# One transformer block on one core: the first modulation vectors loaded in 8 KB rows and halved between two engines, and four smaller moves around the expert stage

## The diff under test

- The 8 MB of w_ada for the first two vectors come as eight units of 128 rows x 8 KB (each row holds both vectors) in place of eight units with 4 KB rows. VectorE takes the even units as before; for the odd units TensorE multiplies by a matrix `cols` whose columns all repeat one entry of silu(c), into the same four banks.
- GpSimd issues the 16 loads of the position-bias table only once the last of these units has landed, and the two broadcasts of b_gate later still, after the rotary key.
- gates times b2 leaves the front; it is added in the combination of the last pair but one, and `out_acc` is cleared instead.
- VectorE, not GpSimd, makes the first selection matrix; the first two bias rows of GpSimd come ahead of the wait for the router's tables.
- The high and low parts of the tokens and of b1 are made earlier in the front.
- Norm roots 2, 3 and 4 are made on GpSimd by a power of -0.5.

```diff
-    units = [("ada", v, u, "dve") for v in (0, 1) for u in range(4)]
+    units = [("ada01", k, "pe" if k % 2 else "dve") for k in range(KD)]
...
+            if n == "ada01":
+                return w_ada[0].rearrange("(p k) n -> p k n", k=KD)[:, name[1]:name[1] + 1, 0:2 * D], 1, 2 * D
...
# GpSimd
             rpb = na_rpb[0]
+            arrived(pool, "ada01", KD - 1)
...
-            for tt in range(TT):
-                pool.dma_start(gates[:, tt, :], b_gate.to_broadcast([P, 2 * D])).then_inc(bgate_in, 16)
             pool.wait_ge(con_in, 32)
...
+            for tt in range(TT):
+                pool.dma_start(gates[:, tt, :], b_gate.to_broadcast([P, 2 * D])).then_inc(bgate_in, 16)
             for tt in range(TT):
                 drained(pool, "uq", tt, 1)
...
+            def inverse_root(g, src):
+                pool.tensor_scalar(st[:, 92:94], src, EPS, None, ALU.add).then_inc(eps_added, 1)
+                pool.wait_ge(eps_added, g - 1)
+                pool.tensor_tensor(st[:, 56 + 4 * g:58 + 4 * g], st[:, 92:94], minus_half[:], ALU.pow).then_inc(rstd, 1)
+                pool.wait_ge(rstd, g + 1)
...
+            pool.memset(out_acc[:], 0.0).then_inc(acc_clear, 1)
...
                 if r == 0:
+                    bias_row(0, 0)
+                    bias_row(1, 1)
                     pool.wait_ge(tabs_made, 1)
# ScalarE
-            for tt in range(TT):
+            for tt in range(TT):
+                act.wait_ge(h2_made, tt + 1)
+                act.activation(xs_hi[:, tt], h[:, tt, :].rearrange("p (q k) -> p k q", k=KD), ACT.Copy).then_inc(xhi_made, 1)
                 b = take(act, "act", "h2T", tt, 0)
...
-            for tt in range(TT):
-                for half in range(2):
-                    b = take(act, "act", "b2", tt, half)
-                    act.activation(out_acc[:, tt, half * BANK:(half + 1) * BANK], b[:], ACT.Copy).then_inc(out_act, 1)
# VectorE
+            odd = st[:, 16:24].rearrange("p (k two) -> p k two", two=2)[:, :, 1:2]
+            dve.tensor_copy(cols[:], odd.to_broadcast([P, KD // 2, P])).then_inc(cols_made, 1)
+
+            def first_ada_unit(k):
...
+                both = acc[:].rearrange("p v n -> p (v n)")
+                dve.scalar_tensor_tensor(both, unit_at("ada01", k), st[:, 16 + k:17 + k], both, ALU.mult, ALU.add).then_inc(ada_used, 1)
...
-                dve.tensor_scalar(pt[:, :, tt], rt[:, EQ + tt], -1.0, None, ALU.add)
+                link(dve.tensor_scalar(pt[:, :, tt], rt[:, EQ + tt], -1.0, None, ALU.add))
+                for x in range(2):
+                    ins = dve.tensor_scalar(sel[:, tt, :, x], iota.rearrange("p (g s) -> p g s", g=2), pt[:, x, tt:tt + 1], None, ALU.is_equal)
+            ins.then_inc(sel_made, 1)
# TensorE
-            mod(0)
-            mod(1)
+            def first_mods():
+                banks = [open_bank(pe, "mod", v, half) for v in range(2) for half in range(2)]
+                pe.wait_ge(cols_made, 1)
+                for k in range(1, KD, 2):
+                    arrived(pe, "ada01", k)
+                    for q, b in enumerate(banks):
+                        ins = pe.matmul(b[:], cols[:, k // 2], unit_at("ada01", k)[:, q * BANK:(q + 1) * BANK], start=(k == 1), stop=False, skip_group_check=True)
+                    ins.then_inc(pe_used, 1)
+                pe.wait_ge(ada_used, 4)
+                for q, b in enumerate(banks):
+                    pe.matmul(b[:], ones, acc[:, q // 2, (q % 2) * BANK:(q % 2 + 1) * BANK], start=False, stop=True, skip_group_check=True).then_inc(full_f, 1)
...
-            pe.wait_ge(b2_in, 16)
-            for tt in range(TT):
-                drained(pe, "gT", tt)
-                for half in range(2):
-                    b = open_bank(pe, "b2", tt, half)
-                    pe.matmul(b[:], gT[:, tt * P:(tt + 1) * P], b2sb[:, half * BANK:(half + 1) * BANK], start=True, stop=True).then_inc(full_f, 1)
...
+                    with_b2 = isinstance(n, int) and n == PAIRS - 2 and not r
+                    if with_b2:
+                        pe.wait_ge(b2_in, 16)
+                        for tt in range(TT):
+                            for part in range(2):
+                                pe.matmul(ps[4 + 2 * tt + part][:], gT[:, tt * P:(tt + 1) * P], b2sb[:, part * BANK:(part + 1) * BANK], start=True, stop=False, skip_group_check=True)
```

More of the change, by code:

```diff
@@ L138, in front_jobs @@
         job("dve", "gT", tt)
-    for tt in range(TT):
-        for half in range(2):
-            job("act", "b2", tt, half)
     return jobs
@@ L237, in build @@
         nmx = tile("nmx", [P, 2, 2])
+        minus_half = tile("minus_half", [P, TT])
         lsum = tile("lsum", [P, 32])
@@ L278, in build @@
         tab = at("tab", A_TAB, [P, NA_H, 6, GRID])
+        cols = at("cols", A_TAB, [P, KD // 2, P])
         acc = at("acc", A_ADA, [P, 2, D])
@@ L335, in build @@
         pe_used, ada_used, head_scored = sem("pe_used"), sem("ada_used"), sem("head_scored")
-        x_again = sem("x_again")
+        x_again, cols_made, eps_added = sem("x_again"), sem("cols_made"), sem("eps_added")
         acc_clear, turned_hi = sem("acc_clear"), sem("turned_hi")
@@ L697, in _ @@
             pool.memset(zero[:], 0.0).then_inc(acc_clear, 1)
+            pool.memset(minus_half[:], -0.5).then_inc(which_made, 1)
+            def inverse_root(g, src):
[3 more added lines that the diff above has]
+                pool.wait_ge(rstd, g + 1)
+            pool.wait_ge(ms, 3)
+            halves = st[:, 40:44].rearrange("p (t h) -> p t h", h=2)
+            pool.tensor_tensor(st[:, 92:94].unsqueeze(2), halves[:, :, 0:1], halves[:, :, 1:2], ALU.add).then_inc(which_made, 1)
+            pool.wait_ge(which_made, 11)
+            inverse_root(2, st[:, 92:94])
+            pool.wait_ge(ms, 4)
+            inverse_root(3, st[:, 44:46])
             pool.wait_ge(x1_made, 2)
@@ L725, in selection @@
                     scalars(scS, E, value)
+                    if isinstance(E, int) and E == 0 and not r:
+                        return
                     for tt in range(TT):
@@ L763, in sweep @@
                 selection(0, 0, first_scalar + 1)
-                bias_row(0, 0)
-                bias_row(1, 1)
+                if r:
+                    bias_row(0, 0)
+                    bias_row(1, 1)
                 weights(0, 0, first_scalar + 2)
@@ L782, in _ @@
             two_sweeps(pool, sweep)
+            pool.wait_ge(ms, 5)
+            inverse_root(4, st[:, 48:50])
         @block.scalar
@@ L893, in _ @@
             make_hi(act, "out", 3)
+            act.wait_ge(b1_in, 16 * 4)
+            act.activation(b1r[:], b1raw[:], ACT.Copy).then_inc(b1_hi, 1)
             for tt in range(TT):
@@ L901, in _ @@
             ins.then_inc(ms, 1)
-            roots(2, 2)
             for tt in range(TT):
@@ L906, in _ @@
             ins.then_inc(ms, 1)
-            roots(3, 2)
             for tt in range(TT):
+                act.wait_ge(h2_made, tt + 1)
+                act.activation(xs_hi[:, tt], h[:, tt, :].rearrange("p (q k) -> p k q", k=KD), ACT.Copy).then_inc(xhi_made, 1)
                 b = take(act, "act", "h2T", tt, 0)
                 act.activation(h2T[:, 0:4, tt * P:(tt + 1) * P], b[:].rearrange("p (c t) -> p c t", c=4), ACT.Copy).then_inc(out_act, 1)
-            act.wait_ge(b1_in, 16 * 4)
-            act.activation(b1r[:], b1raw[:], ACT.Copy).then_inc(b1_hi, 1)
-            act.wait_ge(h2_made, 2)
-            for tt in range(TT):
-                act.activation(xs_hi[:, tt], h[:, tt, :].rearrange("p (q k) -> p k q", k=KD), ACT.Copy).then_inc(xhi_made, 1)
             act.wait_ge(nv1, 2)
@@ L989, in _ @@
             squares([(out_acc[:, tt], (glu, lin)[tt][:].rearrange("p g n -> p (g n)"), D) for tt in range(TT)], 4)
-            roots(4, 2)
         @block.vector
@@ L1004, in _ @@
             link(dve.tensor_tensor(st[:, 16:24], st[:, 0:8], st[:, 8:16], ALU.mult))
+            odd = st[:, 16:24].rearrange("p (k two) -> p k two", two=2)[:, :, 1:2]
+            dve.tensor_copy(cols[:], odd.to_broadcast([P, KD // 2, P])).then_inc(cols_made, 1)
+            def first_ada_unit(k):
+                arrived(dve, "ada01", k)
+                if k == 0:
+                    for i in range(2):
+                        dve.wait_ge(ada_row[i], 16)
+                both = acc[:].rearrange("p v n -> p (v n)")
+                dve.scalar_tensor_tensor(both, unit_at("ada01", k), st[:, 16 + k:17 + k], both, ALU.mult, ALU.add).then_inc(ada_used, 1)
+                dve.wait_ge(ada_used, k // 2 + 1)
             def ada_unit(i, u):
@@ L1018, in ada_unit @@
                 ins.then_inc(ada_used, 1)
-                dve.wait_ge(ada_used, 4 * i + u + 1)
+                dve.wait_ge(ada_used, 4 * (i - 1) + u + 1)
             def inverse(g, n):
@@ L1039, in _ @@
             inverse(0, 2)
[L1040 to L1043, removed]
+            for k in range(0, KD, 2):
+                first_ada_unit(k)
             dve.wait_ge(gain_pre_in, 16)
```

(18 more changed lines are left out.)

## The program it belongs to

```python
mod = silu(c) @ w_ada + b_ada              # w_ada: 1024 x 6144; six vectors of 1024
shift_a, scale_a, gate_a, shift_f, scale_f, gate_f = split(mod, 6)
h = rms_norm(x, g_attn_pre) * (1 + scale_a) + shift_a
proj = h @ w_in                            # neighbourhood attention, latent attention, gates
...                                        # two attentions, merged by sigmoid gates
y = merged @ w_out
x = x + gate_a * rms_norm(y, g_attn_post)
h = rms_norm(x, g_ffn_pre) * (1 + scale_f) + shift_f
# router: softmax over the top 4 of 32 experts; for each token its 4 experts:
#   clamped_swiglu(h @ w1[e] + b1[e]) @ w2[e] + b2[e], weighted by the gate and summed
y = moe_ffn(h)
x = x + gate_f * rms_norm(y, g_ffn_post)
```

## The kernel as it stood

| what | value |
|---|---|
| median of 3 runs | 1418.7 us (1417.12 to 1419.14) |
| profiled execution, its own time | 1413.01 us |
| span of its trace | 1411.2 us |
| TensorE busy | 1241.5 us (88%) |
| VectorE / ScalarE / GpSimd busy | 535.7 / 341.5 / 212.1 us |
| bytes moved by DMA | 470.13 MB, mean 333 GB/s |
| granted TensorE clock, mean | 0.941 |
| chain that ended last | PE 74%, DMA 14%, DVE 6%, ACT 3% |

### One profiled run, no edit

The page is one execution under the profiler, slowest core; times in us unless marked ns, Lnnn a source line. Parts: engine busy times, 40 slices in busy tenths (PEclk is TensorE's granted clock), DMA queues, the critical chain, the costliest instruction groups (busy, mean ns, idle before and its releaser), DMA issues.

```text
span 1411.2 us, 17255 instructions
## 1 busy us (share of the span) xinstructions
PE 1241.5 (88%) x5940; PEld 604.4 (43%) x5941; DVE 535.7 (38%) x614; ACT 341.5 (24%) x487; POOL 212.1 (15%) x334
## 2 busy tenths in 40 slices
PE   0499877786779999999999999999898899999993
PEld 0287656565623434343434344334232343444431
DVE  3652677764512414232232324324233242212243
ACT  1232322353312212221212122222221222111222
POOL 4022332210311101110101111111120110100000
PEclk9699788898589999999999999999999999999997
DMA  9845455564469999999898999999999999998892
GB/s 271 322 124 179 143 195 198 183 227 162 184 274 412 421 416 403 379 423 421 355 421 340 366 370 423 421 422 421 422 422 422 422 421 422 422 383 304 343 392 76
DMA packets 77284, 470.13 MB, mean 333 GB/s; under 512 B 7968, under 2 KB 8112, under 8 KB 27584
## 3 DMA queue, kind: packets, MB, share of 16 engines
q1 hardware_dynamic: 74432, 460.10, 82.4%
q0 software_dynamic: 2816, 9.55, 2.1%
HBM read 466.99 MB, written 2.62 MB: 333 GB/s over the span
## 4 chain that ended last, share of the span: by engine, by line
PE 74%; DMA 14%; DVE 6%; ACT 3%; issue 2%; SPq 1%; ACTq 0%; DVEq 0%
PE bank L1617 31%; PE bank L1631 16%; DMA t_ring<-in_w 11%; PE bank L1375 10%; PE bank L1591 5%; DMA t_ring<-in_w_ada 3%; PE bank L1676 3%; PE bank L1646 1%; PE bank L1604 1%; DVE a_acc L1015 1%; PE bank L1495 1%; PE bank L1471 1%; ACT t_ring_lo L426 1%; SPq L553 1%; DVE t_nmx L1126 1%
## 5 line engine op out<-in xcount | busy, mean ns | idle before, releaser
L1617 PE MATMUL bank<-t_ring,a_tok 128*64 128x512 f32 x1216 | 275.2, 598 | 9.8 <-DMA t_ring<-in_w 9.8
L1631 PE MATMUL bank<-t_ring,a_uT 128*64 128x512 f32 x1152 | 257.8, 598 | 19.0 <-issue 10.2
L1617 PE MATMUL bank<-a_more_ring,a_tok 128*64 128x512 f32 x1152 | 259.7, 599 | 0.3
L1262 DVE SCALAR_TENSOR_TENSOR a_ys_lo<-bank,a_share,a_ys_hi 64x512 fp32r<-64x512 f32 x128 | 90.5, 746 | 227.4 <-ACT a_ys_hi L948 226.4
L964 ACT ACTIVATE a_lin<-bank 128x512 f32<-128x512 f32 x64 | 38.3, 598 | 528.5 <-PE bank L1617 523.1
L1617 PEld LDWEIGHTS bank<-t_ring,a_tok 128*64 128x64 f32 x1216 | 84.2, 137 | 184.4 <-issue 184.0
L1288 DVE TENSOR_SCALAR a_glu<-bank 128x512 f32<-128x512 f32 x64 | 41.8, 689 | 316.9 <-PE bank L1617 316.9
L1631 PEld LDWEIGHTS bank<-t_ring,a_uT 128*64 128x64 f32 x1152 | 81.0, 137 | 182.7 <-issue 182.7
L1617 PEld LDWEIGHTS bank<-a_more_ring,a_tok 128*64 128x64 f32 x1152 | 78.3, 137 | 153.0 <-issue 152.8
L948 ACT ACTIVATE a_ys_hi<-bank,a_share 64x512 fp32r<-64x512 f32 x128 | 80.5, 677 | 230.8 <-PE bank L1631 230.0
L752 POOL COPY a_pick<-a_which_e 128x1 f32 (+1 forms) x32 | 6.0, 188 | 638.6 <-PE bank L1617 638.5
(11 more groups left out here) (221 smaller groups left out, 1286.1 us busy)
## 6 DMA issues: line engine op xcount, KB each, us to landing
t_ring<-in_w SPq DMA_DIRECT2D x256, 1024.0 KB, 12.6
a_more_ring<-in_w SPq DMA_DIRECT2D x128, 1024.0 KB, 11.7
t_ring<-in_w_ada SPq DMA_DIRECT2D x24, 1024.0 KB, 5.2
t_ring<-in_w_in SPq DMA_DIRECT2D x14, 1024.0 KB, 5.9
t_ring<-in_w_out SPq DMA_DIRECT2D x4, 1024.0 KB, 4.9
a_gates<-in_b_gate POOLq DMA_DIRECT2D x2, 1024.0 KB, 26.0
t_ring<-in_w_na_up SPq DMA_DIRECT2D x2, 1024.0 KB, 4.9
t_ring<-in_w_mla_up SPq DMA_DIRECT2D x2, 1024.0 KB, 4.8
```

Of the source, the lines that this page charges most:

```text
L1262: dve.scalar_tensor_tensor(ys_lo[rows, g, part], ps[4 + g][rows, :], share[rows, g, part:part + 1], ys_hi[rows, g, part].bitcast(F32), ALU ...
L1617: ins = pe.matmul(ps[2 * g + c // 2][h * HALF:(h + 1) * HALF], tok[:, g, k, x], w[:, c * BANK:(c + 1) * BANK], start=False, stop=(k == KD ...
L1631: ins = pe.matmul(ps[4 + g][rows * HALF:(rows + 1) * HALF], uT[:, g, 2 * (blk // 2) + k, blk % 2], w[:, k, part * BANK:(part + 1) * BANK], ...
```

## A guess before measuring

The prediction took the kernel's start to be bound by DMA. Its terms, -16 - 7 - 1.5 + 3.5 + 1 = -20 us, gave 1398.5 us, range 1391 to 1407.

## On the chip

New time over old: 0.9856, so faster.

The kernel after takes 1397.01 us (median of 4 runs, 1395.92 to 1397.63), the kernel before 1417.91 us (1414.31 to 1419.14): ratio 0.9856, 95% interval 0.9836 to 0.9876, 20.9 us by the medians. The profiled execution of before lies under all four timed ones, so some 5 us of the timed difference have no trace to be read in.

What follows compares the result with a forecast made beforehand.

Steps and rivals of the forecast that it cites:

- the rate of about 255 GB/s between 17 and 37 us: Kernel start: queues slowed, against 410 GB/s afterwards, while the bias table's small pieces and b_gate broadcasts are under way.
- Sixteen us saved at the start: First modulation vectors: last w_ada unit lands at about 32 us, sums done at about 40 instead of 56.9 us.
- The rival: Start: delayed table and odd units at lower clock (7 us each) hold up projections; 1423 us, slower given 0.02.
- The 3.4 us for the four summing matmuls: End of the first vectors' sums: TensorE's four summing matmuls take 3.4 us after its last odd unit.
- the delayed loads run where DMA is about half busy: After the start: bias table and b_gate, wanted much later, should fit where DMA is about half busy.
- TensorE's odd unit as a piece of the path: Start: after the last landing at about 32 us, TensorE still has its last odd unit, about 3.4 us.
- Seven us at the gather: Before the experts: without b2 product and GpSimd's selection, gather starts at about 373.5 instead of 381.1 us; 7 us saved.
- The b2 product's return, 3.5 us: Expert stage, where TensorE sets the pace: the b2 product comes back at full clock, about 3.5 us lost.
- The start passes through the expert stage: Expert stage: loads follow TensorE's progress, so an earlier start should pass through to the end.
- One and a half us from the roots: Norm roots: without ScalarE's table loads they save about 1.5 us in all.
- One us for a less warmed TensorE: First expert: a less warmed TensorE may cost 1 us.

## Review

### Why the prediction was right

It forecast 1398.5 us from six steps; the kernel takes 1397.0 us. The direction and the largest step held, two small steps did not, one row was misread, and the closeness of the total owes something to chance: the traces alone give 15.7 us where the sum said 20, and the timed runs give 20.9. By the traces 16.7 us were won at the start and 2.0 lost again on the way to the router, 6.6 won at the gather, 3.6 paid for the b2 product and 2.0 lost at the end.

**The main cause: the bias table's loads left the stretch in which the first modulation vectors land.** The prediction read this from the rate of about 255 GB/s between 17 and 37 us against 410 afterwards. Undoing only the order of the GpSimd loads cost 13.5 us (1410.6 us); doing only that in the kernel before brought 17.1 us (1398.9 against 1416.05 us); and the table alone, put back early, took the kernel from 1397.0 to 1411.0 us. Everything else in the change together is worth 1.9 us (1398.9 against 1397.0 us; 3.4 us by the profiled executions), no more than the runs spread. The 13.5 and 17.1 us are 13.8 and 12.3 us by the profiled executions; the runs of the kernel before spread over 8 us, so no run shows that they differ. The prediction named the table's small pieces and the b_gate broadcasts together. The runs part them: the trough is the table's, which cuts the rate to 265 GB/s with all DMA engines busy, while b_gate alone, from the same GpSimd queue but in 8 KB rows, costs about its bytes (407 GB/s kept, 6.4 us). That the size of the table's pieces is the reason is argued, not shown. The 256 bytes follow from the load's shape, runs of 64 float32 numbers (the profile books them in packets of 2 and 4 KB); neighbouring pieces also start only 4 bytes apart, and no run changed the length or the start of a piece alone. The Trainium skill, page "DMA: Bandwidth & Descriptors", section "Specifications", gives 512 bytes as the least transfer for full rate. The traces agree as far as they go, with 256-byte pieces and 421 GB/s falling to 265.

**Sixteen us saved at the start: held.** The forecast was a last landing at about 32 us and sums done at about 40 us; they were 33.1 and 40.2 us, a lead of 16.7 us. The rival, a late table and odd units at the lower clock (7 us each) that hold up the projections, did not come: one unit of the four took 6.39 us, and the table was there 17 us before its first use. The 3.4 us for the four summing matmuls was read wrongly and came out right: the row of before held two matmuls in four records, at a granted clock of 0.58; four of them at full clock took 3.60 us. Also, the forecast had the delayed loads run where DMA is about half busy. That holds for b_gate (DMA share 0.59 from 60 to 100 us) and not for the table, which moved from 37 to 51 us in queues that were full (248 GB/s); the lead shows no cost of it: 16.7 us at the sums, and still 16.7 us when the latent projection starts.

**The new rows and the halving: next to nothing.** The prediction gave them no term of their own, but counted TensorE's odd unit as a piece of the path. With VectorE doing all eight units the kernel took 1397.6 us, and the kernel before with only its loads moved, so with 4 KB rows, VectorE alone and the b2 product in its old place, 1398.9 us. At the end of the sums the kernel after and these two stand at 40.2, 40.9 and 41.6 us.

**Seven us at the gather: held, at 6.5.** The gather waits for the transposed gates, as forecast, and starts 14.8 us after the router's first score instead of 21.3 us. The forecast's own figures, 381.1 and 373.5 us, make 7.6 us. The copy of the gates comes about 1 us later after the scores than before (13.2 against 12.2 us), as VectorE's selections now stand ahead of it.

**The b2 product's return, 3.5 us: held.** It took 3.69 us on the chain; with the product alone put back ahead of the experts the kernel took 1402.2 us, 5.2 us more.

**The start passes through the expert stage: held.** The lead was 21.3 us at the gather and 21.4 us some 970 us later, although in the kernel before waits for loads stand on the chain between about 980 and 1200 us. Loads follow the use of their slots, so they moved with it.

**One and a half us from the roots: missed.** The forecast counted ScalarE's table loads and nothing for the work put in their place. GpSimd's chain has its own latency: from the last sum of squares to the first use of the root the three norms took 1.54, 0.69 and 1.55 us before and 1.45, 1.21 and 1.31 us after, 3.8 against 4.0 us together. The table load of ScalarE (1.28 us) was saved twice, but the power takes 0.72 us, and the middle norm never had a table load to save.

**One us for a less warmed TensorE: right about the clock, wrong about the place.** The first expert was not slower (its 64 w1 matmuls took 15.20 us after, 15.36 before). The clock was lost in the latent projection (0.9 us) and at the very end, where the last w2 product took 10.02 in place of 8.54 us and the last combination ran about 0.8 us longer. The last w2 product took 9.74 to 10.06 us in all six experiments as well, also in the kernel before with only its loads moved, so this is not a cost of the b2 move; the 8.54 us belong to the one traced execution of before.

**What stays open:** why the four timed executions of before lie 1 to 6 us above the traced one, as do 15 of the 16 later ones. No trace of a slower one exists. That the end of the traced one was 2.3 us quicker than in any other kernel fits, but is not shown to be the reason.

### What to carry to other kernels

Before speeding up an engine that waits for loads, look at what else is in the queues in that stretch: here 1.57 MB that nobody needed yet cost 14.0 us, where their bytes at 415 GB/s make 4 us, and moving their issue behind the last urgent load was a one-line change. Compare the moved rate with the busy share: full engines at two thirds of the rate led here to a load in small pieces. Then test the moves one by one: here the order of these loads alone brought 17.1 us, and the rest of the change 1.9 us. Work that must be done anyway can cost half as much where TensorE already runs at full clock as in a gap where it does not (the b2 product: 3.69 against 7.16 us).

### What the runs showed of the hardware

- The bias table's load, in pieces of 256 bytes, slowed not only its own queue: beside it the packets of the other queue, most of them 8 KB rows of w_ada, fell from 419 to 276 GB/s of the engine time that they held. The same loads beside the projections' weights from 37 to 51 us gave 248 GB/s with engines as full.
- A power of -0.5 on GpSimd took 0.72 us for 128 x 2 numbers, where an addition took 0.23 us.
- The same b2 matmuls took 7.16 us in the gap ahead of the experts and 3.69 us inside the stage: granted clocks of 0.50 and 1.00, a factor of 1.94.
